# A hybrid attention and convolution layer on eight cores: convolution gates and 28 key chunks moved between the attention rows

## The chip, the cores and the metric

One Trainium2 chip, one program on all 8 of its cores. The metric is the device time of one execution in microseconds (us), that of the slowest core. Each core works on one half (1024 tokens, in blocks of 256) of one of four prompt sequences, and on one of eight decode samples.

## The reference, cut to what matters

```python
def mixer_layer(h, p_l, pos, conv_hist, attn_fn, ...):
    u = rms_norm(h, g_norm)
    z = u @ w_in                      # 2048 -> 7168
    q, k, v, gate_a, cu, gate_c = jnp.split(z, IN_SPLITS, axis=-1)
    q, k = partial_rope(q, pos), partial_rope(k, pos)
    o = attn_fn(q, k, v, lam)         # 8 heads, two softmax maps each, a = p0 - lam * p1
    o = rms_norm(o, g_subln) * (1.0 - lam_init)
    o_att = o * silu(gate_a)
    ca, cb = jnp.split(cu, 2, axis=-1)
    g = ca * sigmoid(cb)              # GLU
    c = causal_dwconv(concat([conv_hist, g]), w_dw, b_dw)      # 31 taps
    c = silu(layer_norm(c, g_cln, b_cln)) @ w_pw
    o_conv = c * silu(gate_c)
    h = h + concat([o_att, o_conv]) @ w_out
    h = h + sigmoid(rms_norm(h, g_ple) @ w_pg) * (p_l @ w_ple)
```

The prompt has 2048 tokens for each of 4 sequences. Each of 8 decode samples attends to 16384 cached positions through a page table: keys and values, 64 MB each for a sample in float32.

## The kernel before

All five engines run programs that are written out by hand, in order, with counted semaphores (`Sig`). The work has four stages.

**First stage** (`sp_b`, `pool_b`, `pe_b`, `act_b`, `dve_b`). TensorE sums the squares for the norm and then works through slabs of `w_in`, 256 output columns each (1 MB in bf16, 2 MB read as float32), which lie in three buffers `wb`. Slabs 0 to 3 are the queries, 4 to 7 the keys, 8 to 15 the attention and the convolution gates (`act_ga`: 16 channel groups `oc` of three token groups each, evicted with Silu to `scr_gates` in DRAM), 16 to 19 the value projection (68 groups, evicted to `vb` and, through `vst`, to the output). `group` (L515 is its matmul) waits for the eviction six groups back.

Beside it VectorE scores the cached keys of the decode sample (`dve_keys`): 64 chunks of 128x2048 float32, gathered by GpSimd's indirect DMA (`pool_keys`, L458) into the buffers `kc`, then for each a multiplication by the query (L760) and a sum (L763) into `sS`. Chunks 20 to 43 use four buffers, the others two, so that the DMA of chunk j waits for `dk` of chunk j - 2 (or j - 4). After chunk 63 come the sample's own key (chunk 64) and the maximum `mx` (L766).

GpSimd's queue sets the order of the loads. Each slab stands behind five key chunks in it:

```python
for n in range(11, 21):
    pool_keys(18 + 5 * (n - 11), min(64, 23 + 5 * (n - 11)))
    pool_slab(n)
```

**Attention stage** (`sp_att`, `pool_att`, `pe_att`, `act_att`, `dve_att`). It begins with a part called FIRST: the transposition of `mx`, the peak (L1041), the exponential `pS` of the decode scores and four GLU groups. Then come 192 steps. A row is 128 queries of one head and one map (128 rows); its scores take one piece of up to 1024 keys, or two. The order is `QT_ORDER = (6, 7, 4, 5, 2, 3, 0, 1)`, so that the rows of steps 0 to 127 have two pieces each and those of 128 to 191 one. TensorE's step s is: scores of piece s (L1005, with the masks L1008 and L1010; waits for the exponential of piece s - 2), some parts of other work, transposition of piece s - 2 (L1019), other parts, product with the values of piece s - 3 (L1031). VectorE reduces a piece to its maximum (L1184; `nm`, L1188, joins the two), ScalarE takes the exponentials of a whole row behind it, copies the transposed pieces (`aT`) and evicts.

The other parts are dealt out by a planner, `extra_products`: quarters of 48 GLU groups (L1059; 16 groups of three token groups, 512, 512 and 121 columns), halves of 32 decode value products (`pe_val`, L1073, two gathered value chunks each, three buffers `vc`, `pool_value` L923), quarters of 16 convolution halves (`pe_conv`, L1094) and the transpositions of finished rows. It appends to a queue as the share of key columns done, `share(s)`, passes marks, and takes two parts for a step, or three or four where the queue is long. Two PSUM banks serve all of them: `dense_free` waits until the product two before has been evicted. A convolution half needs its input in a stack of shifted copies, which SP builds with 16 DMAs from `scr_g` (`sp_stack`, L906), after `scr_g` itself has been written (L887).

**Tail** (`pool_tail`, `pe_tail`, `act_tail`, `dve_tail`): layer norm of the convolution, the product with `w_pw` and the gates `gcT`. **Last stage** (`*_fin`): `w_out`, `w_pg` and the final norm (L1445).

Of the kernel before, what the change touches and what calls it, by code (L numbers as in the profile page):

```python
# [84 lines left out]
def emit(table):  # L85
# [111 lines left out]
    kc = [at(f"kc{i}", X + 8192 * i if i < 2 else G + 8256 * (i - 2), [128, 2048]) for i in range(4)]  # L197
# [17 lines left out]
    vst2 = [at(f"vst2{i}", W + 16384 + 1024 * i, [128, 256]) for i in range(4)]  # L215
# [59 lines left out]
    k_in = [sig(f"k_in{i}", 16) for i in range(4)]  # L275
# [26 lines left out]
    def sp_b():  # L302
# [25 lines left out]
        for oc in range(16):  # L328
# [16 lines left out]
        sp.wait_ge(*vd.at("dk", 62))  # L345
        sp.wait_ge(*head_out[1].at(23))
        sp.dma_start(out=kc[0][0:1, 0:1024], in_=scr_k).then_inc(*rows_in.mark("self"))
        sp.wait_ge(*vd.at("rot", "k"))
        sp.dma_start(out=o_ks, in_=kc[0][0:1, 0:1024]).then_inc(*ks_out.mark("k"))

    def sp_q_back():
# [3 lines left out]
        for j in range(42, 48):  # L355
            sp.wait_ge(*ga_out[j % 6].at(j))
# [83 lines left out]
    def key_slot(j):  # L440

        return j % 4 if KEYS4[0] <= j < KEYS4[1] else j % 2

# [3 lines left out]
    def pool_keys(j0, j1):  # L447
        for j in range(j0, j1):
# [35 lines left out]
    def pool_b():  # L484
# [49 lines left out]
    def pe_b():  # L534
# [28 lines left out]
        for oc in range(16):  # L563
# [6 lines left out]
        for s in range(4):  # L570
            n = 16 + s
# [66 lines left out]
    def act_v():  # L638
# [6 lines left out]
        act.wait_ge(*vd.at("dk", KEYS4[1] - 1))  # L645
# [17 lines left out]
    def act_b():  # L663
# [24 lines left out]
        for oc in range(16):  # L688
# [58 lines left out]

    def dve_keys():
# [3 lines left out]
        for j in range(65):  # L752
            r, n = (1, 1) if j == 64 else (128, 2)
            b = key_slot(j)
            dve.wait_ge(*(rows_in.at("self") if j == 64 else k_in[b].at(j)))
            if j == 64:
                dve_rot_row("k", kc[0][0:1, 0:1024], 1)
            kv = kc[b][0:r, 0:n * 1024].rearrange("p (t d) -> p t d", t=n)
# [932 lines left out]
```

## Time and profile before

| what | us |
|---|---|
| median of the 3 runs shown | 1927.52 |
| lowest and highest of them | 1906.08, 1967.67 |
| the profiled execution | 1892.85 |
| its span on the slowest core (core 4) | 1891.6 |
| spans of the eight cores | 1855.6 to 1891.6 |

The profiled execution's time is its span and 1.25 us around it. All durations below are of this one execution; it is 34.7 us below the median. PE is TensorE, DVE VectorE, ACT ScalarE, POOL GpSimd, SP SyncE; PEld is TensorE's weight load.

### The profile page before, as it was taken

The page shows a single profiled execution, that of the slowest core. Times are in us where ns is not written, and L with a number is a line of the kernel's source. Part 1 is how long each engine was busy: PE and PEld are TensorE (multiplying, and loading weights), DVE is VectorE, ACT ScalarE, POOL GpSimd, SP SyncE. Part 2 cuts the span into 40 slices and gives each one's busy share as a digit, 9 for nine tenths or more (in the row PEclk, how much of TensorE's full clock was granted, in tenths as well). Part 3 has the DMA queues.
Part 4 walks back from the last instruction along what each step waited for, and adds up shares of the span by engine and source line. Part 5 has one row for each costly group of instructions (what it writes and reads, how often), then busy time and mean ns, then how long its engine had stood idle before and what let it go on. Part 6 is the DMA issues. An engine that isn't in the chain of part 4 may idle for free.

```text
span 1891.6 us, 28639 instructions; the slowest of 8 cores (1855.6 to 1891.6 us)
## 1 busy us (share of the span) xinstructions
PE 1357.5 (72%) x10253; PEld 824.4 (44%) x10283; DVE 817.9 (43%) x1069; ACT 619.8 (33%) x957; POOL 431.6 (23%) x475
## 2 busy tenths in 40 slices
PE   1465296647354696677878787888899639999885
PEld 0243163334232575544444444344455316665553
DVE  1404423446677764234434333233354443234445
ACT  2215121120100121135555444354576540012333
POOL 0003301415333221012222333233454520000000
PEclk9787598787777898888988889899998769999998
DMA  9497378886999669434464464364653396064012
GB/s 214 147 132 111 49 114 154 165 155 170 231 240 243 203 200 212 103 68 63 70 110 75 59 123 93 56 112 72 131 102 57 69 210 169 1 100 79 1 60 119
DMA packets 95284, 228.92 MB, mean 121 GB/s; under 512 B 24998, under 2 KB 60586, under 8 KB 80940
## 3 DMA queue, kind: packets, MB, share of 16 engines
q0 software_dynamic: 25504, 150.48, 41.2%
q1 hardware_dynamic: 69644, 76.61, 17.2%
q8 instruction: 86, 1.41, 0.3%
q14 instruction: 50, 0.41, 0.1%
HBM read 278.96 MB, written 28.31 MB: 162 GB/s over the span
## 4 chain that ended last, share of the span: by engine, by line
PE 43%; DMA 24%; DVE 16%; ACT 8%; issue 7%; POOL 2%; SPq 1%; ACTq 0%; DVEq 0%; POOLq 0%
DMA kc<-cache_k,idx 17%; PE ps L1445 11%; PE ps L1059 6%; PE ps L1005 5%; DVE kc L760 4%; PE ps L1019 3%; DMA xb<-x_norm 3%; PE ps L515 3%; PE ps L1094 3%; DVE sS L763 3%; PE ps L1031 3%; ACT pb L283 3%; DMA rr<-zf 2%; DVE uC L701 2%; PE ps L1301 2%
## 5 line engine op out<-in xcount | busy, mean ns | idle before, releaser
L515 PE MATMUL ps<-uT,wb 128*128 128x382 bf16 (+3 forms) x1536 | 254.4, 331 | 173.9 <-DMA wb<-w_in_sl 96.6
L515 PEld LDWEIGHTS ps<-uT,wb 128*128 128x128 bf16 x1536 | 158.1, 104 | 270.2 <-issue 190.8
L1184 DVE TENSOR_REDUCE smx<-ps 128x1 f32<-128x1024 f32 (+3 forms) x128 | 135.3, 1058 | 298.2 <-PE ps L1005 102.8
L760 DVE TENSOR_TENSOR kc<-kc,qrep 128x2048 f32<-128x2048 f32 (+1 forms) x65 | 161.2, 2481 | 223.3 <-DMA kc<-cache_k,idx 223.1
L283 ACT ACTIVATE aT<-ps 128x1024 bf16<-128x1024 bf16 (+3 forms) x192 | 162.6, 847 | 261.4 <-PE ps L1019 235.4
L458 POOL DMA_INDIRECT kc<-cache_k,idx x64 | 103.3, 1615 | 365.7 <-DVE sS L763 301.5
L283 ACT ACTIVATE pb<-ps,nm 128x1024 bf16<-128x1024 f32 (+3 forms) x192 | 172.8, 936 | 16.2 <-DVE nm L1188 14.1
L1059 PE MATMUL ps<-uT,wb 128*128 128x512 bf16 (+1 forms) x738 | 155.0, 349 | 32.0 <-ACT cT L283 12.3
L1005 PE MATMUL ps<-kT,qT 64*128 64x512 bf16 (+3 forms) x384 | 123.9, 364 | 46.8 <-ACT pb L283 45.9
L763 DVE TENSOR_REDUCE sS<-kc 128x32 f32<-128x2048 f32 (+1 forms) x65 | 147.5, 2270 | 6.7
L1445 PE MATMUL ps<-oT,wf 128*128 128x342 bf16 (+1 forms) x768 | 130.4, 313 | 1.7 <-DVE oT L1388 1.2
L1445 PE MATMUL ps<-gcT,wf 128*128 128x342 bf16 (+1 forms) x768 | 130.6, 313 | 0.0
L1031 PE MATMUL ps<-vb,aT 128*128 128x129 bf16 x1216 | 111.3, 234 | 4.6 <-ACT osb L283 4.1
L1019 PE MATMUL ps<-identb,pb 128*128 128x128 bf16 x1216 | 108.4, 231 | 3.7 <-ACT aT L283 3.6
L1031 PEld LDWEIGHTS ps<-vb,aT 128*128 128x128 bf16 x1216 | 84.5, 105 | 48.1 <-issue 37.5
L1059 PEld LDWEIGHTS ps<-uT,wb 128*128 128x128 bf16 x768 | 67.8, 105 | 81.0 <-issue 43.4
L283 ACT ACTIVATE zf<-ps 128x382 f32<-128x382 f32 (+3 forms) x72 | 33.7, 468 | 190.1 <-DMA rr<-zf 132.2
L1184 DVE TENSOR_REDUCE nm<-ps 128x1 f32<-128x896 f32 (+3 forms) x64 | 57.0, 891 | 87.6 <-PE ps L1010 72.3
L1019 PEld LDWEIGHTS ps<-identb,pb 128*128 128x128 bf16 x1216 | 82.4, 103 | 27.8 <-issue 19.2
L1445 PEld LDWEIGHTS ps<-oT,wf 128*128 128x128 bf16 x768 | 75.5, 98 | 41.2 <-issue 2.4
L1445 PEld LDWEIGHTS ps<-gcT,wf 128*128 128x128 bf16 x768 | 75.8, 99 | 39.4
L515 PE MATMUL ps<-uC,wb 128*128 128x342 bf16 (+1 forms) x384 | 64.9, 334 | 37.4 <-ACT kT L283 21.7
(167 smaller groups left out, 1691.7 us busy)
## 6 DMA issues: line engine op xcount, KB each, us to landing
wb<-w_in_sl POOLq DMA_DIRECT2D x28, 1024.0 KB, 14.0
g<-scr_g SPq DMA_DIRECT2D x256, 35.4 KB
wf<-w_out_sl POOLq DMA_DIRECT2D x8, 1024.0 KB, 21.6
wf<-w_pg_sl POOLq DMA_DIRECT2D x8, 1024.0 KB, 15.0
xb<-x_norm SPq DMA_DIRECT2D x8, 764.0 KB, 33.4
xb<-x_norm SPq DMA_DIRECT2D x8, 684.0 KB, 10.8
hT<-x_tok SPq DMA_DIRECT2D x8, 684.0 KB, 33.3
o_yT<-hT SPq DMA_DIRECT2D x8, 684.0 KB, 3.1
```

What stands on the lines that cost most here:

```text
L283: act.activation(out=out, in_=in_, func=func, **kw).then_inc(*ac.mark(*key))
L458: pool.indirect_dma_start(out=kc[b][:], out_offset=None, in_=cache_k2[:, :], in_offset=bass.IndirectOffsetOnAxis(ap=idx[:, j:j + 1], axis= ...
L515: ins = pe.matmul(ps[0:rows, bank(g), 0:n], lhs(c), rhs(c), start=(c == 0), stop=(c == kc_ - 1))
L760: dve.tensor_tensor(out=kq, in0=kv, in1=qrep[0:r, 0:1024].unsqueeze(1).to_broadcast([r, n, 1024]), op=ALU.mult).then_inc(*vd.mark("kq", j))
L763: dve.tensor_reduce(out=sS[0:r, 2 * j:2 * j + n, :], in_=kq.rearrange("p t (j d) -> p t j d", d=64), axis=AX.X, op=ALU.add).then_inc(*vd.m ...
L1005: ins = pe.matmul(ps[:, b, a0 - s0:a1 - s0], q, kT[64 * m:64 * m + 64, h, key0 + a0:key0 + a1], start=True, stop=not (ctx_end or own_end))
L1019: ins = pe.transpose(turn_view[:, j, :], pb[r % 3][:, c0 + j * 128:c0 + (j + 1) * 128], identb[:])
L1031: ins = pe.matmul(ps[:, 5, m * 129:(m + 1) * 129], aT[k % 2][:, j, :], vb[:, V_SLOT[kb], h, :], start=(key == 0), stop=(key == n - 128))
L1059: ins = pe.matmul(dense_view(i, 128, N), lhs(c), rhs(c), start=(c == 0), stop=(c == 15))
L1094: ins = pe.matmul(ps[32 * g:32 * g + 32, 6 + NUMBER[i] % 2, :].rearrange("p (i t) -> p i t", i=2), dg[oc % 2][:, a, part, g, :], g4[half][ ...
L1184: dve.tensor_reduce(out=out, in_=score_view(s, w), axis=AX.X, op=ALU.max, negate=True).then_inc(*vd.mark("nm", r))
L1445: ins = pe.matmul(ps[:, k % 4, 0:n], wf[oc // 2][:, c, (oc % 2) * 128:(oc % 2 + 1) * 128], feat(c)[:, t0:t0 + n], start=(c == 0), stop=(c ...
```

## The change

The attention gates (channel groups 0 to 7, slabs 8 to 11) stay in the first stage; the value projection follows them (slabs 12 to 15). The convolution gates (channel groups 8 to 15) become slabs 16 to 19 and are worked in quarters between the attention rows, until 35% of the key columns are done; they are evicted by a Tanh on ScalarE and a scalar_tensor_tensor on VectorE, and a factor 0.5 is put into the tail's product. Of the key chunks 36 stay in the first stage, with two buffers; 28 are worked by VectorE in steps 2 to 58 of the attention stage, with three buffers (the third is where `uC` was), and the sample's own key and `mx` in step 60. FIRST is gone. The GLU groups and the decode value products begin after the peak (from the planner's rules: step 65, share 0.41) and end at shares 0.88 and 0.96; the convolution halves follow as soon as their stack is loaded, both stacks of a channel group together. The planner's limits for parts in a step are lower, and it can take five.

```diff
-    kc = [at(f"kc{i}", X + 8192 * i if i < 2 else G + 8256 * (i - 2), [128, 2048]) for i in range(4)]
+    kc = [at(f"kc{i}", (X, X + 8192, C + 22048)[i], [128, 2048]) for i in range(3)]
...
-    GK, GGA, GV = 24, 72, 120
-
-    KEYS4 = (20, 44)
+    GK, GGA, GV = 24, 72, 96
+
+    EARLY = 36
 
     def slot(n):
-        return n % 3 if n < 20 else n % 2
+        return n % 3 if n < 16 else n % 2
...
-            pool.wait_ge(*mm.at("slab", n - 2 if n >= 22 else 18 if n == 20 else 19 if n == 21 else n - 3))
+            pool.wait_ge(*mm.at("slab", n - 2 if n >= 18 else 15 if n == 16 else n - 3))
+        if n == 17:
+            for i in range(32, 36):
+                pool.wait_ge(*v_out[i % 4].at(i))
...
     def key_slot(j):
 
-        return j % 4 if KEYS4[0] <= j < KEYS4[1] else j % 2
+        return j % 2 if j < EARLY else (j - EARLY) % 3
...
-        for n in range(11, 21):
-            pool_keys(18 + 5 * (n - 11), min(64, 23 + 5 * (n - 11)))
+        for n in range(11, 16):
+            pool_keys(18 + 4 * (n - 11), min(EARLY, 22 + 4 * (n - 11)))
             pool_slab(n)
-        pool_slab(21)
+        pool_keys(EARLY, EARLY + 2)
+        pool_slab(16)
+        pool_keys(EARLY + 2, EARLY + 3)
+        pool_slab(17)
...
-        for oc in range(16):
+        for oc in range(8):
             n = 8 + oc // 2
...
         for s in range(4):
-            n = 16 + s
+            n = 12 + s
...
-        act.wait_ge(*vd.at("dk", KEYS4[1] - 1))
...
-    GLU_SHARE = 0.72
+    KEY_STEP = {}
+    for j in range(EARLY, 64):
+        KEY_STEP[j] = min(s for s in range(NP) if share(s + 1) >= 0.37 * (j - EARLY + 1) / (64 - EARLY))
+    KEY_STEP[64] = KEY_STEP[63] + 2
...
+            while nga < 24 and s > 0 and share(s) >= 0.35 * nga / 24:
+                queue += [(gate[nga], q) for q in range(4)]
+                nga += 1
+            if s == KEY_STEP[64] + 1:
+                queue.append((("mx",), 0))
+            if end.get(("mx",), LAST) == s - 2:
+                queue.append((("peak",), 0))
+            if end.get(("peak",), LAST) == s - 2:
+                g0 = share(s)
+            if share(s) >= g0:
+                while ng < 48 and (share(s) - g0) / (GLU_SHARE - g0) * 48 >= ng:
+                    queue += [(glu[ng], q) for q in range(4)]
+                    ng += 1
+                while nv < 32 and (share(s) - g0 - 0.03) / (0.96 - g0) * 32 >= nv and (nv < 31 or ("glu", 7, 2, 1) in end):
+                    queue += [(("val", nv), q) for q in range(2)]
+                    nv += 1
...
-            if nc_ < 16 and loads.get(conv[nc_], LAST) < s - 1 and (share(s) >= 0.45 + 0.03 * nc_ or s >= NP):
+            if nc_ < 16 and loads.get(conv[nc_], LAST) < s - 1:
                 queue += [(conv[nc_], q) for q in range(4)]
                 nc_ += 1
             mine = []
-            budget = 9 if s >= NP else 2 if len(queue) <= 6 else 3 if len(queue) <= 12 else 4
+            budget = 9 if s >= NP else 2 if len(queue) <= 4 else 3 if len(queue) <= 9 else 4 if len(queue) <= 20 else 5
...
+    GLU_SHARE = 0.88
...
+                if i[0] == "peak":
+                    for j in range(3):
+                        pool_value(j)
+                if i[0] == "ga" and i[1] % 2 == 1 and i[2] == 2:
+                    pool_slab(18 + (i[1] - 8) // 2)
...
+            for j in range(EARLY + 3, 64):
+                if KEY_STEP[j - 3] == s - 1:
+                    pool_keys(j, j + 1)
...
+    def pe_ga(i, quarter):
+
+        _, oc, k = i
+        n = 16 + (oc - 8) // 2
+        if quarter == 0:
+            dense_free(i)
+            if k == 0 and oc % 2 == 0:
+                pe.wait_ge(*slab_in[slot(n)].at(n))
+        lhs, rhs = w_tile(n, oc % 2), x_cols(uT, *TOK[k])
+        for c in range(4 * quarter, 4 * quarter + 4):
+            ins = pe.matmul(dense_view(i, 128, TOK[k][1]), lhs(c), rhs(c), start=(c == 0), stop=(c == 15))
...
+                elif i[0] == "ga":
+                    j, n = 3 * (i[1] - 8) + i[2], TOK[i[2]][1]
+                    act.wait_ge(*mm.at(*i))
+                    if j >= 2:
+                        act.wait_ge(*vd.at("ga", 8 + (j - 2) // 3, (j - 2) % 3))
+                    act_step(i, gtmp[j % 2][:, 0:n], dense_view(i, 128, n), AF.Tanh, scale=0.5)
...
+            dve.scalar_tensor_tensor(out=gst2[j % 6][:, 0:n], in0=gtmp[j % 2][:, 0:n], scalar=1.0, in1=dense_view(i, 128, n),
+                                     op0=ALU.add, op1=ALU.mult).then_inc(*vd.mark(*i))
...
     def dve_att():
-        for i in FIRST:
-            dve_extra(i)
         for s in range(LAST):
             if s < NP:
                 dve_peak(s)
...
-            if s == 12:
+            for j in range(EARLY, 65):
+                if KEY_STEP[j] == s:
+                    dve_key(j)
+            if s == KEY_STEP[64]:
+                dve.wait_ge(*vd.at("dk", 64))
+                dve.tensor_reduce(out=mx[:], in_=sS[:].rearrange("p t j -> p j t"), axis=AX.X, op=ALU.max).then_inc(*vd.mark("mx"))
+            if s == END["peak",] + 4:
```

`dve_key(j)` is the body of the loop in `dve_keys` (L760 and L763). In `dve_att` it stands behind the step's maximum and evictions and ahead of the next step's maximum.

## Rows read from the trace of the kernel before

**Rows 1.** The page's first line.
```profile
span 1891.6 us, 28639 instructions; the slowest of 8 cores (1855.6 to 1891.6 us)
```
**Rows 2.** Busy time by stretch (columns: stretch, its length, each engine, PE clock, DMA share, GB/s).
```profile
600.00:766.00 166.00, 118.53 (x950) 95.88 (x949) 105.88 (x47) 30.77 (x85) 37.20 (x26) 0.85 0.78 213
824.50:1075.00 250.50, 199.78 (x1659) 114.34 (x1673) 107.44 (x158) 137.83 (x154) 61.09 (x90) 0.90 0.49 79
1075.00:1496.00 421.00, 360.53 (x3403) 189.07 (x3414) 166.54 (x288) 222.52 (x325) 163.93 (x226) 0.89 0.48 87
```
**Rows 3.** The chain that ended last, 748 to 820 us (start, us, what).
```profile
748.86 12.19 DMA wb<-w_in_sl
...
802.52 3.60 DVE mx L766
808.40 12.18 PE ps L1059 x49
```
**Rows 4.** Timeline of PE, first stage (start, us, idle before).
```profile
496.37 16.22 PE L515 MATMUL ps<-uT,wb 128*128 128x342 bf16 x96 [24.72 <-DMA wb<-w_in_sl]
...
761.30 16.85 PE L515 MATMUL ps<-wb,uC 128*128 128x256 bf16 x128 [14.30 <-DMA wb<-w_in_sl]
777.98 15.97 PE L515 MATMUL ps<-wb,uT 128*128 128x256 bf16 x144
```
**Rows 5.** Timeline of POOL: slab 11 is issued.
```profile
476.90 0.60 POOL L438 DMA_DIRECT2D wb<-w_in_sl  x1
```
**Rows 6.** Timeline of DVE, key chunks: 17, 45 and 63.
```profile
443.25 11.78 DVE L760 TENSOR_TENSOR kc<-kc,qrep 128x2048 f32<-128x2048 f32 x1 [3.27 <-DMA kc<-cache_k,idx]
...
624.21 2.28 DVE L760 TENSOR_TENSOR kc<-kc,qrep 128x2048 f32<-128x2048 f32 x1
626.60 2.29 DVE L763 TENSOR_REDUCE sS<-kc 128x32 f32<-128x2048 f32 x1
...
766.00 2.29 DVE L763 TENSOR_REDUCE sS<-kc 128x32 f32<-128x2048 f32 x1
```
**Rows 7.** Timeline of DVE, attention stage: the maxima of steps 0, 6, 7 and 8.
```profile
824.47 2.22 DVE L1184 TENSOR_REDUCE smx<-ps 128x1 f32<-128x1024 f32 x2
...
841.84 1.23 DVE L1184 TENSOR_REDUCE smx<-ps 128x1 f32<-128x1024 f32 x1 [1.98 <-PE ps L1008]
846.74 1.09 DVE L1184 TENSOR_REDUCE smx<-ps 128x1 f32<-128x896 f32 x1 [3.68 <-PE ps L1010]
...
851.02 1.23 DVE L1184 TENSOR_REDUCE smx<-ps 128x1 f32<-128x1024 f32 x1 [2.92 <-PE ps L1008]
```
**Rows 8.** Timeline of PE: scores after a long wait and a short one.
```profile
828.31 1.01 PE L1005 MATMUL ps<-kT,qT 64*128 64x512 bf16 x2 [2.88 <-ACT pb L283]
...
835.30 0.59 PE L1005 MATMUL ps<-kT,qT 64*128 64x512 bf16 x2 [0.48 <-ACT pb L283]
```
**Rows 9.** Timeline of POOL: one of a batch's products.
```profile
864.22 0.61 POOL L973 TENSOR_TENSOR osb<-osb,orl 128x256 f32<-128x256 f32 x1
```
**Rows 10.** Groups by shape, 823 to 1507 us (busy us, mean ns, idle before).
```profile
L1059 PE MATMUL ps<-uT,wb 128*128 128x512 bf16 x423 | 114.9, 407 | 24.4 <-ACT cT L283 10.4 <-ACT sgb L283 3.2 <-DVE dacc L1235 2.3
...
L1073 PE MATMUL ps<-vc,pS 128*32 128x512 bf16 x256 | 40.4, 431 | 11.0 <-ACT cT L283 4.0 <-DVE gT L1215 3.0 <-ACT sgb L283 2.9
...
L1059 PE MATMUL ps<-uT,wb 128*128 128x121 bf16 x256 | 25.7, 241 | 7.2 <-DVE orl L1248 2.3 <-ACT cT L283 1.9 <-DVE oT L1226 1.8
```
**Rows 11.** Busy time by stretch: steps 96 to 111 and 144 to 159 (columns as in 2).
```profile
1201.10:1266.80 65.70, 51.24 (x492) 26.08 (x488) 21.01 (x39) 29.69 (x41) 22.99 (x27) 0.90 0.43 72
...
1385.00:1437.10 52.10, 49.68 (x579) 26.46 (x579) 26.50 (x36) 36.82 (x44) 26.99 (x41) 1.00 0.66 120
```
**Rows 12.** Timeline of PE: a GLU group behind a convolution's eviction.
```profile
1281.33 2.23 PE L1059 MATMUL ps<-uT,wb 128*128 128x512 bf16 x7 [3.27 <-ACT cT L283]
```
**Rows 13.** Timeline of SP, one stack of shifted copies.
```profile
1155.27 8.35 SPq L906 DMA_DIRECT2D g<-scr_g  x16
```
**Rows 14.** The tile scr_g: its writes, from issue to landing.
```profile
DMA to landing us min/median/max: 6.3/8.2/12.9
```

More of the change, by code:

```diff
@@ L354, in sp_q_back @@
             sp.wait_ge(*v_out[j % 4].at(j))
-        for j in range(42, 48):
+        for j in range(18, 24):
             sp.wait_ge(*ga_out[j % 6].at(j))
@@ L562, in pe_b @@
             mm.also("slab", n)
-        for oc in range(16):
+        for oc in range(8):
             n = 8 + oc // 2
@@ L687, in act_b @@
                 act_rot(2)
-        for oc in range(16):
+        for oc in range(8):
             act_ga(oc)
@@ L843, in extra_products @@
                 if q == 0:
-                    if end[order[-2]] >= s or end[order[-1]] > s:
+                    if len(order) > 1 and end[order[-2]] >= s or order and end[order[-1]] > s:
                         break
@@ L850, in extra_products @@
             parts.append(mine)
-        assert ng == 48 and nv == 32 and nc_ == 16 and not queue, (ng, nv, nc_, len(queue))
+        assert nga == 24 and ng == 48 and nv == 32 and nc_ == 16 and not queue, (nga, ng, nv, nc_, len(queue))
         return number, end, parts, loads
+    GLU_SHARE = 0.88
     NUMBER, END, PARTS, LOADS = extra_products()
     BY_NUMBER = {d: i for i, d in NUMBER.items()}
-    FIRST = [i for i in NUMBER if END[i] < 0]
     EXTRA = [[i for i in NUMBER if END[i] == s] for s in range(LAST)]
@@ L944, in pool_att @@
     def pool_att():
-        for i in FIRST:
-            if i[0] == "glu" and i[3] == 0:
-                pool_glu(i)
-        for j in range(3):
-            pool_value(j)
         for s in range(LAST):
@@ L1097, in pe_conv @@
             ins.then_inc(*mm.mark(*i))
+    def pe_ga(i, quarter):
[8 more added lines that the diff above has]
+            ins = pe.matmul(dense_view(i, 128, TOK[k][1]), lhs(c), rhs(c), start=(c == 0), stop=(c == 15))
+        if quarter == 3:
+            ins.then_inc(*mm.mark(*i))
+            if k == 2 and oc % 2 == 1:
+                mm.also("slab", n)
     def pe_part(i, q):
-        if i[0] == "conv":
+        if i[0] == "ga":
+            pe_ga(i, q)
+        elif i[0] == "conv":
             pe_conv(i, q)
@@ L1110, in pe_att @@
         pe.wait_ge(*ac.at("ev", GV + 67))
-        for i in FIRST:
-            for q in range(4 if i[0] == "glu" else 1):
-                pe_part(i, q)
         pe.wait_ge(*o_in.at("q"))
@@ L1145, in act_att @@
     def act_att():
-        act.wait_ge(*vd.at("peak"))
-        act_step(("pS",), pS[:, 0:2064], sS[:].rearrange("p t j -> p (t j)"), AF.Exp, scale=0.125)
-        for i in FIRST:
-            if i[0] == "glu" and i[3] == 0:
-                act_gate(i)
         for s in range(LAST):
@@ L1237, in dve_att @@
     def dve_att():
-        for i in FIRST:
-            dve_extra(i)
         for s in range(LAST):
```

100 lines of the change are left out of this document (57 added, 43 removed).

## The prediction

> **What bounds the kernel now.** I read the busy time by stretch first, then the chain of waits, then the timelines of the engines in the two stages that the change touches. The stretches show two regimes [rows 2]. From 600 to 766 us TensorE is busy 118.5 of 166 us while the DMA share is 0.78: the first stage waits for loads. In the attention stage TensorE is busy 199.8 of 250.5 us (steps 0 to 64) and 360.5 of 421 us (the rest), that is 80% and 86%. The chain says what ends the first stage: slab 19 is issued on POOL only at 748.9 us, lands 12.2 us later, and the last value group follows; then the sample's own key, the maximum of all scores and the FIRST part stand in series until 820 us [rows 3]. Each slab stands behind five key chunks in POOL's queue, and TensorE waits for each: 24.7 us before slab 11, 14.3 us before slab 19 [rows 4]. The first maximum of the attention rows is at 824.5 us [rows 7].
>
> The attention stage has another bound. A row of two pieces is a loop: the maximum of its first piece, that of its second (4.9 us later in the pair shown), then `nm`, an exponential and the next scores (4.3 us from the second maximum to the next row's first) [rows 7]. Where TensorE has much to do it is the bound itself: 49.7 of 52.1 us in steps 144 to 159 [rows 11].
>
> **First stage: what goes.** The trace until slab 11 is issued at 476.9 us [rows 5] stays nearly as it is. Behind that slab POOL's queue holds four chunks and a slab, four times, the last with two chunks. With two buffers chunks 46 to 63 took (766.0 - 626.6) / 18 = 7.7 us each, slabs between them included [rows 6]; so slabs 12, 13 and 14 are issued near 508, 539 and 570 us, slab 15 near 585. They land 12.2 us [rows 3] to 19.5 us (slab 11, 476.9 to 496.4 [rows 4, 5]) later. A value slab takes TensorE 16.85 + 15.97 = 32.8 us [rows 4]. With slab 12 worked from 527 us, four slabs end at 527 + 4 x 32.8 = 658 us: TensorE and the loads are about equal here. FIRST is gone, so the first maximum comes at 658 instead of 824.5 us: -166 us (bounds: -173 with the faster landing, -145 if each chunk takes 9.3 us).
>
> **Step 1: a new wait.** Slab 16 goes into slab 15's buffer, so it is issued only when the value projection is done. TensorE asks for it in step 1, and everything behind stands in its queue: scores, transpositions, value products. 12.2 us to landing, less two pieces of scores: +10 us (bounds 5 and 17).
>
> **First part of the attention stage (to step 64): what a key chunk costs.** A chunk takes VectorE 2.28 + 2.29 us and a gap, 4.7 us [rows 6]. By the planner's rule 21 of the 28 stand in an even step (2 to 14 and 32 to 58), between the two maxima of one row; 7 stand in an odd step (17 to 29), behind `nm`. VectorE's idle time (143 of 250.5 us [rows 2]) does not hide the 21: the second maximum comes 1.2 + 4.7 + 0.1 = 6.0 us behind the first, and 4.3 us follow [rows 7]. A row is then 10.3 us; it is 250.5 / 32.5 = 7.7 us now. 21 x 2.6 = +55 us. In an odd step the chunk runs beside the exponential and the next scores, and the second maximum follows at once, as its scores are ready: 6.0 + 1.3 us against 7.7, so nothing (bounds -0.4 and +1.5 each). TensorE stands some 4 us in each of the 21 rows. After 2.88 us of standing its two score matmuls took 1.01 us, at a granted clock that had fallen towards the 1.2 GHz level, after 0.48 us 0.59 us [rows 8]: +0.5 us, +10 us in all. Step 60 gets the own key, its rotation and the maximum (3.6 us [rows 3]), some 8 us of VectorE, and step 63 the peak: +8 us. What was there is replaced, not added to: the gate groups stand where GLU groups and value products stood, and such rows aren't bound by TensorE. VectorE's two-operand multiplications can be held up by GpSimd: chunk 17's took 11.78 us beside the rotation, 2.28 us otherwise [rows 6]. GpSimd's products here are 0.61 us long [rows 9], five in each of 7 batches: 0 to 21 us, I take 4. Sum +77 us (bounds +45 and +115).
>
> On that last point the Trainium skill ("SBUF — State Buffer", who interferes with whom) says that a tensor_tensor with both inputs in SBUF contends with GpSimd's reads and that the loser is held for the whole instruction. Chunk 17 agrees. By that rule all 21 us could fall due and the first part would be +94 instead of +77.
>
> **Second part (steps 65 to 191): the work that was pushed back.** Counted by the planner's rules, 115 more GLU quarters and 24 more value halves stand here. A GLU matmul is (114.9 + 25.7) / 679 = 0.207 us on average, a quarter 0.83 us; a value half is 40.4 / 64 = 0.63 us [rows 10]: 95 + 15 = 110 us at the mixed clock of that trace, and I take 100 since a busier TensorE was granted 1.00 against 0.90 [rows 11]. Idle now are 421 - 360.5 = 60.5 us [rows 2]. Denser stretches have less: 22% at steps 96 to 111, 5% at 144 to 159 [rows 11]. With 8% idle the part takes (360.5 + 100) / 0.92 = 501 us: +80 us.
>
> Two waits come on top. First, the stack: `sp_stack` now follows its own channel group's last GLU at once. Write `scr_g`, 8.2 us to landing [rows 14], 16 DMAs, 8.35 us [rows 13]: 17 us and the last landing; the planner asks for it 3 to 5 steps of 3 to 5 us later, and the group after GLU 7 after three short steps. 0 to 5 us each, 10 for the last: +15 us (bounds 0 and 40). Second, the bank: with three to five parts in a step, 82 products start in the step after the one in which their bank's last user ended, against 27 before. ScalarE evicts in its own order, behind exponentials; one such start cost 3.27 us [rows 12]. The 27 stand beside 42.6 us of idle time [rows 10], 1.6 us each; 55 more would be 88 us, but such a wait mostly takes the place of the wait for an exponential behind it: +5 us (bounds 0 and 88). Second part: +100 us (bounds +50 and +190).
>
> The tail changes by nothing: its product's operation on VectorE only gets a factor. All 256 value and convolution matmul groups stand in the same number; no load is added.
>
> **The sum.** -166 + 10 + 77 + 100 = +21 us on 1892.85 us (the span of 1891.6 [rows 1] and 1.25 around it), 1.1%: 1914 us. That execution was 34.7 us below the median of the runs shown; on the median's scale 1927.5 + 21 = 1948.5 us. About 2% is what a measurement of this kernel can tell from no change.
>
> **The rivals.**
> *Faster: the pushed-back work falls into idle time.* If the second part's idle time falls to 5% as in steps 144 to 159 [rows 11], the clock rises with it and neither wait bites, it is +60; if in the first part standing costs no clock and the rows with a chunk gain from the work taken out, +45. -166 + 5 + 45 + 60 = -56: 1871.5 us. For it speaks the densest stretch; against it that ScalarE's order sets when banks come free, and does so more often now.
> *Slower: PSUM banks and stacks bound the second part.* Place: `dense_free` and the conv parts in TensorE's queue. Price: 55 more starts at 1.1 to 1.6 us and 25 us at the stacks, +175 in place of +100. -166 + 10 + 77 + 175 = +96: 2023.5 us. It decides (over +2%, 38 us) from 117 us in the second part on, that is from 0.4 us a start. For it: 3.27 us in a single case [rows 12]; against: the waits for exponentials that it replaces.
> *GpSimd holds the chunks.* +21 for +4: +38 us in all, 1965.5 us.
> *The change doesn't shorten the first stage.* If the chunks go on at the pace before chunk 17 (11 us), slab 15 comes near 630 and the stage ends at 675 to 680: -147, in all +40, 1967.5 us. Against it: from chunk 45 on two buffers gave 7.7 us.
>
> **Chances.** Forecast (within some 35 us of +21) 0.42; faster rival 0.24; slower rival 0.22; GpSimd 0.05; first stage 0.07. The forecast's own range is 1915 to 1985. The faster rival lies at -56 and beyond the bound nearly always; the slower side gets 0.22, half of the two small rivals and some of the forecast's upper edge. Faster by over 2%: 0.25; within: 0.43; slower: 0.32. The range to hold 8 in 10: from 1873 to 2010 us.
>
> **What would show it.** Value slabs with little waiting between them and a first maximum near 658 us; one wait for `wb` at step 1; rows of 10.3 us where a chunk stands in an even step and about 7.5 where in an odd one; a step 65 near 995 us; then 520 us to the last piece, with more TensorE waits on ScalarE's evictions and on `g`. Wrong if the rows with a chunk are not longer than 9 us, if the second part takes less than 480 or more than 560 us, or if the first maximum comes after 680 us.

## The result, and the profile after

The change makes the kernel slower: 2083.4 us median (2068.1 to 2128.9, 4 runs) against 1918.8 (1906.1 to 1967.7, 4 runs), ratio 1.079, 95% interval 1.057 to 1.100. I had forecast +21 us and a range up to 2010 us. By stage it went like this; core 6 is the slowest after, so both columns are of core 6. A stage begins and ends at the start of one of VectorE's maxima:

| stage, core 6 | before | after | moved | forecast |
|---|---|---|---|---|
| to the first maximum of the rows | 820.7 | 657.6 | -163.1 | -166 |
| steps 0 to 63 | 246.2 | 339.7 | +93.5 | +87 |
| steps 64 to the last maximum | 414.0 | 672.9 | +258.9 | +100 |
| behind it, to the end of the span | 391.9 | 396.9 | +5.0 | 0 |
| span | 1872.8 | 2067.1 | +194.3 | +21 |

In the execution profiled after the change cores 4 to 7 ran at a slightly lower clock than cores 0 to 3 (0.832 against 0.843), and core 6 is the extreme: the third line is +233 us on core 0 (424.9 to 657.9) and +211 to +259 us over the eight cores. The first line is -145 to -197 us over them, the second +92 to +97. The page of after:

```profile
span 2067.1 us, 28745 instructions; the slowest of 8 cores (2000.5 to 2067.1 us)
PE 1431.0 (69%) x10283; PEld 855.3 (41%) x10283; DVE 816.5 (40%) x1093; ACT 618.9 (30%) x957; POOL 406.4 (20%) x475
...
PE 40%; DMA 21%; DVE 14%; issue 11%; ACT 8%; SPq 4%; POOL 2%; ACTq 0%; DVEq 0%; POOLq 0%
```

The last line shown is the chain that ended last. DMA has 21% of it, and 11% is issue (time in which an engine waited for nothing that the profile shows) and 4% SP's queue.

**First stage.** The timeline of PE (core 6) answers to [rows 4]:

```profile
499.05 16.03 PE L517 MATMUL ps<-uT,wb 128*128 128x342 bf16 x96 [21.27 <-DMA wb<-w_in_sl]
526.14 16.13 PE L517 MATMUL ps<-wb,uC 128*128 128x256 bf16 x128 [11.07 <-DMA wb<-w_in_sl]
542.11 15.97 PE L517 MATMUL ps<-wb,uT 128*128 128x256 bf16 x144
558.01 14.15 PE L517 MATMUL ps<-wb,uC 128*128 128x256 bf16 x128
...
639.87 15.97 PE L517 MATMUL ps<-wb,uT 128*128 128x256 bf16 x144
656.73 0.59 PE L1038 MATMUL ps<-kT,qT 64*128 64x512 bf16 x2 [0.89 <-ACT vst L286]
...
664.66 2.44 PE L1142 MATMUL ps<-uT,wb 128*128 128x342 bf16 x8 [6.49 <-DMA wb<-w_in_sl]
```

The value projection starts at 526 us and ends at 656, four slabs with one wait of some 6 us among them, and the first scores follow at once. The new wait for slab 16 is the last line: 6.5 us, where I had 10.

**Steps 0 to 63.** The timeline of DVE shows a row with a key chunk (L758, L761) between its two maxima (L1236), and the start of the next row; it answers to [rows 7]:

```profile
688.20 0.51 DVE L1259 SCALAR_TENSOR_TENSOR gst<-gtmp,ps 128x342 bf16<-128x342 f32 x1 [2.56 <-ACT gtmp L286]
688.63 1.22 DVE L1236 TENSOR_REDUCE smx<-ps 128x1 f32<-128x1024 f32 x1
689.76 2.28 DVE L758 TENSOR_TENSOR kc<-kc,qrep 128x2048 f32<-128x2048 f32 x1
692.15 2.29 DVE L761 TENSOR_REDUCE sS<-kc 128x32 f32<-128x2048 f32 x1
694.36 1.08 DVE L1236 TENSOR_REDUCE smx<-ps 128x1 f32<-128x896 f32 x1
...
698.32 0.51 DVE L1259 SCALAR_TENSOR_TENSOR gst<-gtmp,ps 128x341 bf16<-128x341 f32 x1 [2.61 <-ACT gtmp L286]
698.75 1.22 DVE L1236 TENSOR_REDUCE smx<-ps 128x1 f32<-128x1024 f32 x1
```

From first maximum to first maximum is 10.1 us, where I had 10.3. This row is one of the shorter: the 21 rows with a chunk in their even step take 9.6 to 15.1 us, 11.1 on average, and the seven with one in their odd step 10.0 on average, where I had 7.5. What I had not seen is the first line: VectorE stands 2.56 us for the gate's Tanh before it gets to the row. Such waits come to 44.9 us in the steps 0 to 63 of this core (22 times).

**Steps 64 to the last.** Busy time by stretch on core 6, columns as in [rows 2]; first before, then after. The last line is steps 0 to 63 of after:

```profile
1067.00:1481.00 414.00, 350.81 (x3438) 184.96 (x3434) 167.32 (x289) 223.11 (x326) 163.88 (x226) 0.94 0.49 87
```

```profile
997.00:1670.00 673.00, 492.87 (x3996) 247.82 (x3996) 184.11 (x326) 232.56 (x341) 199.99 (x271) 0.84 0.49 83
657.00:997.00 340.00, 214.03 (x1547) 131.26 (x1545) 230.09 (x214) 142.34 (x166) 59.70 (x80) 0.77 0.37 108
```

TensorE's busy time grew by 142 us, of which I had 100, and its standing time from 63 to 180 us. The granted clock fell from 0.94 to 0.84, and the surplus of busy time goes with that: the same matmuls took 443.7 us at 0.91 in e3 below. The waits of PE in that stretch (us in total, times, longest):

```profile
PE ps L1127 <- DMA g<-scr_g: 48.1, 6, 13.0
PE ps L1092 <- ACT sgb L286: 16.8, 9, 3.1
PE ps L1092 <- ACT cT L286: 15.7, 6, 3.1
PE ps L1106 <- ACT sgb L286: 12.2, 5, 3.0
PE ps L1106 <- DMA vc<-cache_v,idx: 12.0, 5, 4.3
PE ps L1038 <- ACT pb L286: 10.2, 11, 1.5
PE ps L1079 <- ACT cT L286: 9.7, 3, 3.6
PE ps L1106 <- ACT cT L286: 7.5, 3, 2.9
PE ps L1127 <- ACT sgb L286: 6.7, 3, 2.6
```

The first line is the stack of shifted copies, six times with up to 13 us. The lines with sgb and cT are PSUM banks that ScalarE had not evicted yet: 68.6 us in the six lines shown. With the smaller rows all waits for evictions by ScalarE and VectorE come to some 100 us. In the kernel before the same view, steps 64 to the last on core 4, begins so:

```profile
PE ps L1005 <- ACT pb L283: 13.8, 17, 1.5
PE ps L1059 <- ACT cT L283: 12.3, 4, 3.8
PE ps L1073 <- ACT cT L283: 4.0, 2, 2.8
```

The first line is the wait for an exponential. There were 13.8 us of it in the whole stretch (14.3 on core 6), and that row decides the question on which my forecast failed (below).

One stack, in the chain of waits of after:

```profile
1059.68 10.46 DMA scr_g<-gT
1081.00 5.31 PE ps L1127 x48
```

The convolution's input is written to DRAM at 1059.7, the 32 DMAs of its two stacks are issued from 1070.3 on, and the first product stands until 1081.0.

### The profile page after: what moved, and what is told of

It is laid out like the page before. It is cut to its first block, busy times and chain, and to the rows that moved or that the text cites. A ratio compares the mean times of both kernels' runs of the same rounds, so it can differ in the third digit from the quotient of the medians.

```text
span 2067.1 us, 28745 instructions; the slowest of 8 cores (2000.5 to 2067.1 us)
## 1 busy us (share of the span) xinstructions
PE 1431.0 (69%) x10283; PEld 855.3 (41%) x10283; DVE 816.5 (40%) x1093; ACT 618.9 (30%) x957; POOL 406.4 (20%) x475
## 4 chain that ended last, share of the span: by engine, by line
PE 40%; DMA 21%; DVE 14%; issue 11%; ACT 8%; SPq 4%; POOL 2%; ACTq 0%; DVEq 0%; POOLq 0%
PE ps L1510 10%; DMA kc<-cache_k,idx 9%; PE ps L517 6%; PE ps L1092 5%; DVE kc L758 4%; PE ps L1038 4%; PE ps L1127 4%; ACT pb L286 3%; DMA scr_g<-gT 3%; DVE smx L1236 2%; SPq L936 2%; PE ps L1064 2%; PE ps L1052 2%; DMA g<-scr_g 2%; DMA o_v<-vst 2%
## 5 line engine op out<-in xcount | busy, mean ns | idle before, releaser
L517 PE MATMUL ps<-uT,wb 128*128 128x382 bf16 (+3 forms) x1152 | 201.5, 343 | 129.6 <-DMA wb<-w_in_sl 44.6
L1236 DVE TENSOR_REDUCE smx<-ps 128x1 f32<-128x1024 f32 (+3 forms) x128 | 134.7, 1055 | 373.3 <-PE ps L1038 166.3
L758 DVE TENSOR_TENSOR kc<-kc,qrep 128x2048 f32<-128x2048 f32 (+1 forms) x65 | 168.9, 2598 | 184.9 <-DMA kc<-cache_k,idx 184.7
L517 PEld LDWEIGHTS ps<-uT,wb 128*128 128x128 bf16 x1152 | 122.5, 107 | 208.5 <-issue 143.5
L1038 PE MATMUL ps<-kT,qT 64*128 64x512 bf16 (+3 forms) x384 | 131.2, 385 | 108.2 <-ACT pb L286 107.3
L1092 PE MATMUL ps<-uT,wb 128*128 128x512 bf16 (+1 forms) x768 | 166.6, 366 | 42.7 <-ACT sgb L286 16.8
L457 POOL DMA_INDIRECT kc<-cache_k,idx x64 | 76.7, 1199 | 512.9 <-DVE sS L761 508.8
L761 DVE TENSOR_REDUCE sS<-kc 128x32 f32<-128x2048 f32 (+1 forms) x65 | 147.5, 2269 | 7.2 <-DVE kc L758 0.5
L1236 DVE TENSOR_REDUCE nm<-ps 128x1 f32<-128x896 f32 (+3 forms) x64 | 57.0, 891 | 225.2 <-PE ps L1043 214.0
L1127 PE MATMUL ps<-g,kT 128*32 128x512 bf16 x1024 | 81.7, 470 | 57.8 <-DMA g<-scr_g 48.1
L1052 PE MATMUL ps<-identb,pb 128*128 128x128 bf16 x1216 | 117.3, 244 | 4.3 <-ACT aT L286 4.2
L1092 PEld LDWEIGHTS ps<-uT,wb 128*128 128x128 bf16 x768 | 68.7, 108 | 112.2 <-issue 75.8
L1142 PE MATMUL ps<-uT,wb 128*128 128x342 bf16 (+1 forms) x384 | 91.0, 384 | 22.9 <-DVE gst L1259 16.4
L1052 PEld LDWEIGHTS ps<-identb,pb 128*128 128x128 bf16 x1216 | 92.1, 111 | 27.8 <-issue 15.1
## 6 DMA issues: line engine op xcount, KB each, us to landing
wb<-w_in_sl POOLq DMA_DIRECT2D x28, 1024.0 KB, 18.3
```

Source lines behind the costliest of these rows:

```text
L517: ins = pe.matmul(ps[0:rows, bank(g), 0:n], lhs(c), rhs(c), start=(c == 0), stop=(c == kc_ - 1))
L758: dve.tensor_tensor(out=kq, in0=kv, in1=qrep[0:r, 0:1024].unsqueeze(1).to_broadcast([r, n, 1024]), op=ALU.mult).then_inc(*vd.mark("kq", j))
L761: dve.tensor_reduce(out=sS[0:r, 2 * j:2 * j + n, :], in_=kq.rearrange("p t (j d) -> p t j d", d=64), axis=AX.X, op=ALU.add).then_inc(*vd.m ...
L1038: ins = pe.matmul(ps[:, b, a0 - s0:a1 - s0], q, kT[64 * m:64 * m + 64, h, key0 + a0:key0 + a1], start=True, stop=not (ctx_end or own_end))
L1052: ins = pe.transpose(turn_view[:, j, :], pb[r % 3][:, c0 + j * 128:c0 + (j + 1) * 128], identb[:])
L1092: ins = pe.matmul(dense_view(i, 128, N), lhs(c), rhs(c), start=(c == 0), stop=(c == 15))
```

## The experiments

All on eight cores; each is the changed kernel with the edit shown, where not said otherwise. The table at the end has their stages. Stage times come from one profiled execution of each kernel; where cores differ much, the range over the eight cores stands beside core 6. Theory A: TensorE stands at the stacks. Theory B: it stands for PSUM banks.

**e1_slack: the convolution is asked for later**

```diff
-            if nc_ < 16 and loads.get(conv[nc_], LAST) < s - 1:
+            if nc_ < 16 and loads.get(conv[nc_], LAST) < s - 7:
```

> The changed kernel with one number changed: a convolution half is asked for seven steps after its stack's loading begins, not one (so it starts 8 to 13 steps behind it, as in the kernel before, instead of 3 to 6). Theory A (TensorE stands at the stacks: 48 us on the slowest core, 8 to 13 us a time): the wait for g goes to under 5 us, the stretch from step 64 to the last piece (672 us) loses 50 to 90 us, since the clock no longer falls behind each wait; time about 2010. Theory B (the second part is set by PSUM banks that come free late, and the stack waits only take the place of those): the g wait goes, bank waits grow by as much, time within 15 us of the changed kernel.

Measured: steps 64 to the last 601.1 us instead of 672.9 on core 6 (-72; core 0 -57; all cores -33 to -72), on core 6 within theory A's 50 to 90, 64 of the 72 in steps 64 to 127. The waits for `g` (48.1 us) are gone, and those for evictions stay, at some 90 us for 100. The edit also shifts the plan: 70 products start one step behind their bank's last user instead of 82, so a part of the 72 us can be the banks' (10 to 20 by the fall of their waits and by e8's price of a start, an estimate). Such a start, in the step behind the one in which the bank's last user ended, is called a close start below. The time is 2085.9 us (2037.4 to 2124.5), ratio 1.057 (1.026 to 1.087); the expected 2010 us did not come, as the first stage was up to 100 us longer on some cores in that run (first maximum at 709.5 on core 0, 660.9 on core 6). The stacks are a cause, and not the larger part of 259 us.

**e2_odd: the key chunks behind both maxima**

```diff
-        KEY_STEP[j] = min(s for s in range(NP) if share(s + 1) >= 0.37 * (j - EARLY + 1) / (64 - EARLY))
+        KEY_STEP[j] = min(s for s in range(NP) if share(s + 1) >= 0.37 * (j - EARLY + 1) / (64 - EARLY)) | 1
```

> The changed kernel with every key chunk of the attention stage moved to an odd step, behind both maxima of its row (21 of 28 stand between the two maxima). My step: a chunk between the maxima lengthens its row by 2.6 us or more, one behind them costs next to nothing: steps 0 to 63 (340 us) lose 50 to 65 us, time down by as much. Rival: VectorE's 4.6 us cost the same wherever they stand, since the next row's first maximum then comes late: steps 0 to 63 lose less than 15 us.

Measured: steps 0 to 63 301.5 us instead of 339.7 (-38; core 0 -36, core 4 -42): between my 50 to 65 and the rival's 15. The time is 2048.7 us (2047.8 to 2102.7), ratio 1.057 (1.047 to 1.066). The timeline of DVE says why:

```profile
744.56 0.51 DVE L1259 SCALAR_TENSOR_TENSOR gst<-gtmp,ps 128x342 bf16<-128x342 f32 x1 [2.55 <-ACT gtmp L286]
744.99 2.28 DVE L758 TENSOR_TENSOR kc<-kc,qrep 128x2048 f32<-128x2048 f32 x1
747.38 2.29 DVE L761 TENSOR_REDUCE sS<-kc 128x32 f32<-128x2048 f32 x1
749.59 2.21 DVE L1236 TENSOR_REDUCE smx<-ps 128x1 f32<-128x1024 f32 x2
751.91 0.15 DVE L1240 TENSOR_REDUCE nm<-smx 128x1 f32<-128x2 f32 x1
754.67 0.51 DVE L1259 SCALAR_TENSOR_TENSOR gst<-gtmp,ps 128x341 bf16<-128x341 f32 x1 [2.61 <-ACT gtmp L286]
```

The two maxima now follow each other at once, as I had said, but the chunk does not start behind `nm`: a gate's eviction stands ahead of it and waits 2.6 us for a Tanh, which itself stands behind the row's two exponentials on ScalarE. Such a row is still 10.1 us. The edit also puts the peak one step later and so changes the plan behind it: 63 close starts instead of 82, and steps 64 to the last 637.5 us on core 6 (-35; +15 to -35 over the cores).

**e3_gap: two steps between a bank's last user and the next**

```diff
-                    if len(order) > 1 and end[order[-2]] >= s or order and end[order[-1]] > s:
+                    if len(order) > 1 and end[order[-2]] >= s - (s < NP) or order and end[order[-1]] > s:
```

> The changed kernel with one rule of the planner changed: before step 192 a product starts no earlier than two steps after the one in which its PSUM bank's last user ended (82 starts were one step after, now none; parts move to later steps, convolution 7 ends at step 189 instead of 166). Theory B (bank waits bound the second part): the 95 us in which TensorE stands for evictions by ScalarE and VectorE go to under 30, the second part loses 50 to 80 us. Theory A: bank waits go but the wait for exponentials and stacks grows, or the work pushed to the last steps gives it back: the second part loses less than 20 us.

Measured: steps 64 to the last 512.2 us instead of 672.9 (-161; core 0 -132, core 4 -125; all cores -106 to -161), about twice what theory B had asked for; 1968.4 us (1951.0 to 1982.1), ratio 1.012 (0.996 to 1.029). Busy time by stretch, then the waits of PE, core 6:

```profile
989.00:1501.00 512.00, 443.71 (x3992) 233.41 (x3991) 183.16 (x325) 235.25 (x340) 200.06 (x271) 0.91 0.62 109
```

```profile
PE ps L1106 <- DMA vc<-cache_v,idx: 32.2, 12, 10.9
PE ps L1038 <- ACT pb L286: 19.3, 15, 2.0
PE ps L1127 <- DMA g<-scr_g: 7.2, 2, 5.4
...
PE ps L1079 <- ACT cT L286: 1.1, 2, 0.6
PE ps L1106 <- ACT cT L286: 1.0, 1, 1.0
PE ps L1092 <- ACT sgb L286: 0.8, 1, 0.8
```

The bank waits are gone, some 4 us for 100, and only 9 us of them came back as waits for exponentials (10.2 to 19.3). Standing time fell by 112 us and busy time, for the same matmuls, by 49 us, with the granted clock at 0.91 instead of 0.84. Waits of 2 to 13 us strewn over the stretch so cost twice: once as standing time and once in the clock behind them. The Trainium skill ("TensorE: Matmul & The Clock Gate", a second HAM failure mode) describes such a case, TensorE idling briefly between groups while it cycles through PSUM banks, and throughput lost to the clock; this pair agrees, with 443.7 against 492.9 us of busy time. The edit also moves convolutions later and so takes most of the stack waits along (48.1 to 7.2 us), so the 161 us are not the banks' alone; e6 tells more.

**e4_keys_back: all 64 key chunks in the first stage**

```diff
-    EARLY = 36
+    EARLY = 64
...
-    KEY_STEP = {}
+    KEY_STEP = {63: 58}
...
-            pool_keys(18 + 4 * (n - 11), min(EARLY, 22 + 4 * (n - 11)))
+            pool_keys(18 + 10 * (n - 11), min(EARLY, 28 + 10 * (n - 11)))
             pool_slab(n)
-        pool_keys(EARLY, EARLY + 2)
         pool_slab(16)
-        pool_keys(EARLY + 2, EARLY + 3)
```

> The changed kernel with the 28 key chunks back in the first stage (ten chunks between two slabs); gates, GLU groups, own key and maximum stay where the change puts them. By my steps: the first maximum comes 46 x 7.2 us behind chunk 17, near 790 instead of 658 us (+132), steps 0 to 63 fall from 340 to about 265 us (-75), the rest stays at 670: +55 us. If instead the moved chunks cost the second part something too (DMA, VectorE, clock), the net is under +30; if the net is below 0, moving the chunks was itself a loss.

Measured: first maximum at 821.5 us on core 6 (834.1 on core 0), steps 0 to 63 245.9 us, the rest 659.4 us (670.4 on core 0): +164, -94, -14. 2219.5 us (2148.0 to 2229.3). In the first two stages moving the 28 chunks is a gain of some 70 us on core 6; the loss is in what was pushed behind them. The chunks cost the second part nothing: without them there it is 14 us shorter to 41 us longer over the cores. Steps 0 to 63 came back to the 246 us of the kernel before (I had expected 265), though they still hold the gates, the wait for slab 16 (6.3 us) and the maximum `mx`. So all of the +93.5 us there are the chunks, some 3.4 us each.

**e5_evict_first: ScalarE evicts ahead of the exponentials**

```diff
         for s in range(LAST):
-            if s < NP and ROWS[PIECES[s][0]][5][-1] == s:
-                act_exp(PIECES[s][0])
             for i in EXTRA[s - 1] if s > 0 else ():
...
+            if s < NP and ROWS[PIECES[s][0]][5][-1] == s:
+                act_exp(PIECES[s][0])
             u = UNIT_OUT.get(s)
```

> The changed kernel, its planner untouched, with ScalarE's order changed: in each step it evicts the products that ended in the step before and only then takes the row's exponentials (the change has it the other way round). The 82 starts one step behind their bank's last user stay. If the bank waits come from ScalarE's order (an eviction behind two exponentials of 0.9 us each, and behind the maximum that they wait for), the waits for sgb and cT (70 us on the slowest core) fall to under 25, and steps 64 to the last lose 50 to 110 us of their 665. If what cost time was only that many products are dealt out in a step, they lose less than 20 us.

Measured: steps 0 to 63 321.3 us (-18), the rest 623.3 us (-49.6 on core 6, just short of the 50 to 110 expected; -9 to -54 over the cores, -14 on core 0). 2041.9 us (2021.1 to 2062.0). The four waits for sgb and cT that lead in its view still come to 34.6 us, more than the 25 that I had asked for. ScalarE's order is a part of the bank waits, and by no means all: an eviction one step behind is too late even when it is ScalarE's first work. That ScalarE first waits for the transposed piece of the step before is a possible part of it, argued and not shown.

**e6_gap_act: the distance only behind what ScalarE evicts**

```diff
-                    if len(order) > 1 and end[order[-2]] >= s or order and end[order[-1]] > s:
+                    if len(order) > 1 and end[order[-2]] >= s - (s < NP and (order[-2][0] == "conv" or order[-2][0] == "glu" and order[-2][3] == 0)) or order and end[order[-1]] > s:
```

> The changed kernel with the two-step distance only behind products that ScalarE evicts (GLU gates, convolution halves; 32 of the 82 close starts), not behind those of VectorE (50). If ScalarE's evictions are the cause, this gives nearly all of what the distance behind every product gave (137 us in steps 64 to the last): 90 to 140 us. If the cause is the density of parts in a step, it gives less than half of it, as products are held back less.

Measured: steps 64 to the last 573.0 us on core 6 (-100; core 0 -85, core 4 -78; all cores -61 to -100), within the 90 to 140 expected on core 6 alone, and about two thirds of what the distance behind every product gave (-161, -132, -125). 2019.0 us (2012.0 to 2061.1), ratio 1.031 (1.014 to 1.047). Core 0 shows the banks by themselves, as the stack waits stayed there (busy time by stretch and the first line of the waits, first after, then e6):

```profile
950.00:1608.00 658.00, 494.54 (x3996) 251.27 (x3994) 184.83 (x327) 233.47 (x341) 199.98 (x271) 0.83 0.49 85
PE ps L1127 <- DMA g<-scr_g: 35.5, 5, 11.9
```

```profile
1021.00:1595.00 574.00, 455.39 (x3998) 237.36 (x3998) 183.50 (x328) 234.52 (x343) 199.91 (x273) 0.89 0.57 97
PE ps L1127 <- DMA g<-scr_g: 34.1, 3, 14.6
```

The waits for sgb and cT fell from some 74 to 5 us there, the time by 85 us: 45 of standing and 39 of busy time, at a clock of 0.89 for 0.83. So the close starts behind ScalarE, 32 of the 82, cost some 85 us without any help from the stacks: 2.7 us each, or 2.2 if the six behind VectorE that went with them are counted in. The 50 behind VectorE are not free (44 are left here, with some 33 us of waits), and the stack waits are in the rest of the difference to e3 as well.

**e7_gap_odd_slack: the three together**

Edits of e3 and e2, and the one of e1 with `s - 3`.

> The changed kernel with three edits at once: the two-step distance behind every product, the key chunks in odd steps, a convolution half asked for three steps behind its stack's loading instead of one. If the three act apart: steps 0 to 63 330 - 39 = about 292 us, the rest 510 less 10 to 25 of stack waits = about 490: 1895 to 1935 us, at or a little below the kernel before. If they lean on the same standing time of TensorE, at most 30 us below the one with the distance alone.

Measured: steps 0 to 63 285.2 us, the rest 492.8 us: I had 292 and 490. 1890.5 us (1878.6 to 1907.2), ratio 0.963 (0.945 to 0.981) to the kernel before. The sum of the three comes out as if they acted apart, and the changed kernel so mended is faster than the one before (the interval lies below 1, its upper end at 0.981).

**e8_before_gap: the kernel before with the distance**

```diff
-                    if end[order[-2]] >= s or end[order[-1]] > s:
+                    if end[order[-2]] >= s - (s < NP) or end[order[-1]] > s:
```

> The kernel before with the same two-step distance in its planner (27 of its starts are one step behind). If a close start costs there what it costs in the changed kernel (137 us for 82, 1.7 us each), steps 0 to the last lose 20 to 45 us of 671. If its close starts hide in the waits for exponentials, since it deals out two parts in most steps, nothing: within 10 us.

Measured: steps 0 to the last 619.2 us instead of 660.2 on core 6 (-41; core 0 -50), 16 of them before step 64. 1909.4 us (1883.4 to 1998.3); the spread is too large for a verdict on the whole. So 27 close starts cost 41 us in the kernel before too: 1.5 us each. In e3 the same quotient over all the steps is 1.6 us on core 4, 1.7 on core 0 and 2.1 on core 6, with the stack waits in it.

**e9_plus_evict: e7 and ScalarE's order of e5**

> The version with the three edits (distance, odd steps, stack) and besides ScalarE's evictions ahead of the exponentials. On the change alone that order gave 17 us in steps 0 to 63 and 25 to 40 in the rest, with the waits for evictions. If those were the same waits that the distance removes, nothing is left in the second part: within 8 us of its 497 us, and steps 0 to 63 stay at 285 +- 10. If the order helps by itself (banks come free sooner, VectorE too), another 20 us or more.

Measured: steps 0 to 63 260.9 us (e7 285.2), where I had 285, and the rest 502.6 us (e7 492.8; core 0 506.2 against 493.4, core 4 492.6 against 506.6), nothing, as I had said. 1856.6 us (1829.8 to 1904.9), ratio 0.944 (0.932 to 0.957): the fastest version. The 24 us in the first part are the Tanh of e2's lines, which no longer stands behind the exponentials. VectorE's waits for it in steps 0 to 63, core 6, first e7, then e9:

```profile
DVE gst L1259 <- ACT gtmp L286: 29.2, 11, 2.7
```

```profile
DVE gst L1259 <- ACT gtmp L286: 1.8, 5, 0.6
```

**e10_early44: 44 chunks in the first stage**

```diff
-    EARLY = 36
+    EARLY = 44
...
-            pool_keys(18 + 4 * (n - 11), min(EARLY, 22 + 4 * (n - 11)))
+            pool_keys(18 + 6 * (n - 11), min(EARLY, 24 + 6 * (n - 11)))
```

on top of e7.

> The version with the three edits, with 44 key chunks in the first stage instead of 36 (six between two slabs) and 20 in the attention stage. A chunk in an odd step costs about (285 - 230) / 28 = 2 us (230 is steps 0 to 63 of the kernel before with the distance): eight fewer, 16 us less there. In the first stage, by my step: with 36 the value slabs are worked one behind the other, with 44 the loads set the pace again, 8 x 7 = 56 us later, less what stood idle: the first maximum 35 to 55 us later. Net +20 to +40 us. If the first stage were not bound by its chunks, the net would be -16.

Measured: steps 0 to 63 277.8 us (-7; cores 0 and 4 -6 and -13), where I had -16. The first maximum came 14 us earlier on core 6 and 70 and 82 us later on cores 0 and 4. 1920.3 us (1887.6 to 1984.4), ratio 0.978 (0.971 to 0.986) against e7's 0.963 (0.945 to 0.981). The intervals overlap, and the first stage differs by more than that between kernels that have the same one: inconclusive.

**e11_before_gap_evict: the kernel before with both**

The edit of e8 and the order of e5.

> The kernel before with the distance and ScalarE's evictions ahead of the exponentials. The distance alone gave 42 us of 660 in the steps. If the order acts only through close starts, it gives nothing more: within 8 us of 389 + 230. It also tells whether the best version without the change (two mends in place) stands above or below the best with it: by the stages, 820 to 850 + 619 against 625 to 690 + 785, the changed one ahead by 25 to 50 us.

Measured: 230.6 + 395.6 us in the steps on core 6, against e8's 230.4 + 388.8: nothing more. 1906.8 us (1901.9 to 1912.9), ratio 0.979 (0.971 to 0.987). Against the same runs of the kernel before e9 is at 0.944 (0.932 to 0.957). The intervals are apart: each kernel with its mends (e9 has the odd steps and the later convolutions besides), the change is a gain of some 50 us by the medians.

Stages on core 6, us. The first stage differs by up to 58 us on core 6, and by up to 110 us on core 0, between kernels that have the same one:

| kernel | first maximum at | steps 0 to 63 | 64 to 127 | 128 to the last |
|---|---|---|---|---|
| before | 820.7 | 246.2 | 249.9 | 164.1 |
| after | 657.6 | 339.7 | 360.8 | 312.1 |
| e1_slack | 660.9 | 341.0 | 297.1 | 304.0 |
| e2_odd | 715.9 | 301.5 | 344.9 | 292.6 |
| e3_gap | 659.2 | 330.0 | 275.4 | 236.8 |
| e4_keys_back | 821.5 | 245.9 | 352.1 | 307.3 |
| e5_evict_first | 702.1 | 321.3 | 333.0 | 290.4 |
| e6_gap_act | 692.4 | 339.9 | 313.2 | 259.8 |
| e7_gap_odd_slack | 693.0 | 285.2 | 254.8 | 238.0 |
| e8_before_gap | 870.9 | 230.4 | 229.6 | 159.2 |
| e9_plus_evict | 688.4 | 260.9 | 266.1 | 236.5 |
| e10_early44 | 678.9 | 277.8 | 268.0 | 242.0 |
| e11_before_gap_evict | 852.8 | 230.6 | 236.3 | 159.3 |

## Why the prediction was wrong, by its own steps

**First stage (-166): right.** It was -163 on core 6, 657.6 us where I had 658. That the two meet within a us is luck, as single cores lie at -145 to -197; but the mean over all cores, of the eight kernels here that have the new first stage against the three that have the old one, is -172. e4 shows it from the other side.

**Step 1 (+10): 6.5 us.** Right in kind.

**First part (+77): right in size (with step 1 +87, measured +93.5), but partly by luck.** Two misses cancelled. I had 69 us for the chunks and 18 for the rest (step 1, own key, `mx` and peak). By e4 the chunks cost all of the 94 us and the rest, after what was taken out of these steps, nothing. The rows with a chunk in the even step took 11.1 us on average, where I had 10.3. The claim that a chunk in an odd step costs nothing failed: e2 gave 38 us where 50 to 65 should have gone, because a gate's eviction stands ahead of the chunk in VectorE's queue and waits for a Tanh behind two exponentials. e9 took that away and gave 24 us more. I had counted the gates' time on each engine and not where they stand in its order. The bound for GpSimd was not reached: the 29 key multiplications of steps 0 to 63 took 65.3 us, 2.25 us each (row below), though one took 13.61 us beside the rotation in the first stage. By the rule of the Trainium skill on the shared port ("SBUF — State Buffer", who interferes with whom) the part would have been +94. It was 87 (93.5 less the 6.5 of step 1). Two of the 29 multiplications overlapped GpSimd tensor operations, of 0.6 to 2.5 us, and took 2.29 and 2.39 us, so no part of that is the rule's here; the trace has none of them beside GpSimd work as long as the rotation's 14 us. The group of these multiplications, by line, after, steps 0 to 63 (count, busy us and mean ns, idle before):

```profile
L758 DVE TENSOR_TENSOR kc<-kc,qrep 128x2048 f32<-128x2048 f32 (+1 forms) x29 | 65.3, 2251 | 0.1
```

**Second part (+100): this is the step that failed; it measured +259 (core 0 +233), and at 673 us it lies beyond the 560 that the prediction gave as a sign of being wrong.** Three terms of it:

- *The bank, +5 (bounds 0 and 88).* The failed sentence is that such a wait mostly takes the place of the wait for an exponential behind it. The kernel before had 13.8 us of those waits in this stretch, so no more than that could be replaced, and by e3 only some 9 us were; the trace had that row and I did not use it. e3 took the close starts away and gave 161 us on core 6 and 125 to 132 on cores 0 and 4, a part of it from the stacks; e6 gave 78 to 100 for the 32 behind ScalarE alone, 85 of it on core 0 with the stack waits unchanged; e8 showed the same price in the kernel before. On core 0 e3 took only 17 us of stack waits with its 132 us (35.5 to 18.3); at e1's rate there of 1.6 us gained for each of them, some 100 us are left for the banks, an estimate. That lies above my upper bound of 88, which had standing time only and no clock.
- *The stack, +15 (bounds 0 and 40).* 48.1 us of waits, and 33 to 72 us back when they were taken away (e1), the shifted plan of e1 included. The durations were right (10.5 us for the write, then the DMAs), but I took 0 to 5 us a time (10 for the last) where 6 waits averaged 8 us, and again no clock.
- *The work pushed back, 100 us at a busier and so faster clock, and 8% idle.* Given as 461 us busy in 501. e3 has 443.7 busy in 512, and e7 leaves +79 us on core 6 (+69 on core 0) where this term was +80: it was good for a kernel without the waits. The other 180 us (164) are the two terms above with their clock, for which I had 20. In the changed kernel the clock went the other way than I had argued, 0.84 instead of 0.94, while TensorE's busy share fell from 85% to 73%.

The slower rival named the right place, `dense_free` and the stacks, and priced it at +175 in place of +100; it had a chance of 0.22. Its price was 84 us short on core 6, and short on every core. Without the three waits the same change is 3.7% faster than the kernel before (e7), and with ScalarE's order mended 5.6% (e9).

**What stays open.** How e3's 161 us divide was only taken apart for ScalarE's 32 starts (e6, core 0). For the 50 behind VectorE no run has the distance with the old stack waits. The waits for value chunks rose to 32 us in e3 and 30 in e7 and were left. Why the first stage differs by up to 58 us on core 6 and 110 us on core 0 between kernels in which it is the same was not found, and e10 is undecided because of it.

## What to carry to other kernels

When work is packed more densely between the steps of a pipeline, count how many products start one step behind the last user of their PSUM bank, and look at where the eviction stands in its engine's order: such a start cost 1.5 to 2 us here on average, and 2.2 to 2.7 us where ScalarE evicted behind its exponentials, with the clock. Before writing that a new wait replaces an old one, read how much of the old one there is in that stretch. A producer's store, reload and first use need their own distance in the plan as well; here some 21 us, four to five steps.

## What the runs showed of the hardware

In steps 64 to the last of this kernel short waits went with a lower clock of TensorE, though it was busy most of the time. On core 6, busy 493 of 673 us with waits of 2 to 13 us strewn in, the granted clock over the stretch was 0.84; with most of the waits gone (443.7 of 512 us) it was 0.91, and the same matmuls took 49 us less of busy time. On core 0, with only the waits for ScalarE's evictions gone (e6), it was 0.89 for 0.83, and 39 us less. So each us of standing taken away gave 0.4 to 0.9 us of busy time back.
